# Two-layer mixer kernel: the four state-space output products placed together, ahead of the attention steps

## The chip, the cores and the metric

One core of one Trainium2 chip runs the whole program. The metric is the device time of one execution, in microseconds. Three runs of the kernel before took 3496.2, 3496.72 and 3501.81 us, so its median is 3496.72 us.

## What is computed

Two blocks follow each other, each of two layers, on 512 tokens of width 1024 in float32. The first block (MLA attention and differential attention) is not touched. In the second block every layer is: a gated feed-forward, a token mixer, a second gated feed-forward. Cut to the mixer, which the change touches, the reference is:

```python
def token_mixer(h, w_in, ...):
    u, q, k, v, f, g_a, g_b = jnp.split(h @ w_in, cuts, axis=-1)
    y_ssm = s5_ssm(u, ...)                       # 32 groups of 16 channels, 64 complex states each
    z_val, z_gate = jnp.split(jax.nn.gelu(y_ssm) @ glu_w, 2, axis=-1)
    y_a = z_val * jax.nn.sigmoid(z_gate)
    attn = forgetting_attention(q, k, v, f + forget_b)   # 8 heads of 64, causal, blocks of 128 queries
    y_b = attn @ attn_w_out
    merged = jax.nn.sigmoid(g_a) * y_a + jax.nn.sigmoid(g_b) * y_b
    return merged @ w_out
```

`s5_ssm` is a scan with diagonal complex states. Its output is the real part of C times the states, plus a skip of the input.

## The kernel before, in words

The program is written by hand, one instruction stream for each engine, with semaphores between them. `second_block` (from L1345) is a hardware loop over the two layers, so all that is said of the mixer below happens twice in an execution. Large products take float32 apart into a high and a low part and make three matmuls of 128x128 by 128x512 for each 128 of the inner dimension (`mm3`, L156 to L160). Their weights come through a ring of four slots: SP loads a block, ACT takes the high part (`hi`, L144), POOL the low part (L152). PE then uses it.

The scan is done in chunks of 8 tokens. PE injects the inputs into chunk states (L1951), DVE scans and turns them (L2640 to L2656, semaphore `states`), and then four **state-space products** make the outputs: `y_product(i)` (L1974 to L1986) makes for each of 8 groups of states three small matmuls of 64 columns, L1983 (`Mt` by `U`), L1984 (`Cr` by `Xr`) and L1985 (`Ci` by `Zi`), into one PSUM bank. The first of them waits for `states` and for `m_in`, the 32 small transfers by which SP copies the taps `Kn` into `Mt` (L1701). ACT copies each finished product to `Yc` (`take_chunk`, L2209). Once `y` 3 is read, SP writes `Yc` to memory (L1717), waits, and reads it back in another order into `ych` (L1719). From `ych`, ACT and DVE make the gelu, piece by piece, in the functions `gelu(j)` of each engine: for each of four token blocks a square on ACT (L2216), a scaling and a product on DVE (L2285, L2665), a tanh on ACT (L2219) and three operations on DVE (two under L2289 and L2285, and L2671), which end in `zh` and `zl`. The product that follows the attention reads these two.

The attention runs as 16 **steps** (`g` from 0 to 15), four query blocks for each of four pairs of heads. Step g has the query block q = g mod 4, and its row length is (q+1) times 128. In a step PE does:

- `turn_probs(2g)` and `turn_probs(2g+1)` (L1993): turns the probabilities of two heads, (q+1) transposes each, into the bank of `("t", j)`, from which ACT copies them to `PT` (L2242);
- `scores(g+2)` (L1967, L1970, L1972): the scores of two steps ahead, whose maxima DVE takes (L2675), whose exponentials ACT takes (`exps`, L2226) and which DVE scales (L2684, L2685);
- in steps 2 to 5 only: `y_product(g - 2)`;
- `gate_parts(g)`: a part of one of the gate columns 10 to 15, 6, 9 or 12 matmuls (`parts`);
- `attend(g)` (L2005): the turned probabilities by the values.

Before the steps stand `scores(0)`, `scores(1)` and the last whole gate, `gate(9)` (24 matmuls). It lies under the softmax chain of the first steps.

The eight PSUM banks are dealt out in advance by `hold(label, bank)`. The turned probabilities have bank 4 alone for the first 12 of 32 (steps 0 to 5) and banks 4 and 5 in turn after that. The four products have bank 5, gates from 10 on bank 7, the attention's output bank 6.

SP's order around this is: gates 14 and 15 of the weights, blocks 0, 1 and 2 of the merge weights, the wait for `y` 3, the writes and the read of `Yc`, merge blocks 3 to 9. ACT's order is: the exponentials 0 to 3, the tanh of gate 9 (L2188) with the high part of block 13, and then the copies, exponentials and gates of each step, with `take_chunk(g - 2)` behind the exponentials of steps 2 to 5. `gelu` begins at j = 20 on ACT and at j = 21 on DVE (j = 2g or 2g+1), so its DVE work lies in steps 10 to 14.

Of the kernel before, what the change touches and what calls it, by code (L numbers as in the profile page):

```python
# [1376 lines left out]
def second_block(nc, mem, consts, ring, bank, xT, xh, xl, l, mod_b, norm_pre,  # L1377
# [116 lines left out]
    def hold(label, b):  # L1494
        turn[label] = (b, used[b])
        used[b] += 1
# [36 lines left out]
        hold(("g", f), f % 4 if f < NFA - 2 else f - NFA + 8)  # L1533
    NI = HF * TT
    NS = NI // 2
    YS = 2
    for f in range(NFA, NF):
        hold(("g", f), 7)
    for j in range(2 * YS + 8):
        hold(("t", j), 4)  # L1540
    for i in range(4):
        hold(("y", i), 5)
    for j in range(NI):
        hold(("s", j), j % 4)
        if j >= 2 * YS + 8:
            hold(("t", j), 4 + j % 2)
    for p in range(HF // 2):
        hold(("o", p), 6)
    for m in range(KT):
# [35 lines left out]
    def wait_read(eng, label):  # L1585
        b, k = turn[label]
        eng.wait_ge(evac[b], k + 1)
# [36 lines left out]
    def _(sp):  # L1624
# [47 lines left out]
        def merge_block(i):  # L1672
            if i % 2 == 0:
                glu_block(i // 2)
            else:
                fetch(sp, ring, B_MG + i, (B_MG + i) % 4, awo[:, :, i // 2 * P:(i // 2 + 1) * P])
# [32 lines left out]
            gate(10 + i)  # L1709
        for f in (14, 15):  # L1710
            gate(f)
        for i in range(3):
            merge_block(i)
        wait_read(sp, ("y", 3))
        yv = y_dram.rearrange("(g m) (t c) -> m t g c", m=SG, t=CH)
        for t in range(CH):
            sp.dma_start(yv[:, CH - 1 - t, :, :], Yc[t * SG:(t + 1) * SG, :, :]).then_inc(s["y_out"], 16)  # L1717
        sp.wait_ge(s["y_out"], 16 * 8)
        sp.dma_start(ych[:, :, :, :].rearrange("p t s c -> p t (s c)"), y_dram.rearrange("(t p) c -> p t c", p=P)).then_inc(s["y_in"], 16)  # L1719
        for i in range(3, 10):  # L1720
            merge_block(i)
        for f in (10, 11):
            sp.wait_ge(*kept(f))
# [38 lines left out]
    def _(pe):  # L1762
# [138 lines left out]
        def gate(f, ks=range(KT)):  # L1901

            out = free(pe, ("g", f)) if 0 in ks else held(("g", f))
            wh, wl = weights(B_G + f, f % 4)
            for k in ks:
                cc = slice(k * P, k * P + P)
                last = mm3(nc, out, wh[:, cc], wl[:, cc], xh[:, k, :], xl[:, k, :], k == 0, k == KT - 1)
            if KT - 1 in ks:
                last.then_inc(ring.used, 1)
# [51 lines left out]
        def scores(g):  # L1961
            p, q = divmod(g, TT)
            n = (q + 1) * P
            out = [free(pe, ("s", 2 * g + side))[:, 0:n] for side in range(2)]
            for side in range(2):
                r = slice(side * 64, side * 64 + 64)
                nc.tensor.matmul(out[side], QT[r, p, q * P:n], KTr[r, p, 0:n], start=True, stop=False)  # L1967
            for side in range(2):
                h, r = 2 * p + side, slice(side * 64, side * 64 + H2)
                nc.tensor.matmul(out[side], pick[r, h:h + 1].broadcast_to([H2, P]), cum_hl[r, 0:n], start=False, stop=False)  # L1970
            for side in range(2):
                nc.tensor.matmul(out[side][:, q * P:n], ident_r[:, :], mask_r[:, :], start=False, stop=True).then_inc(s["scores"], 1)  # L1972

        def y_product(i):  # L1974
            if i == 0:
                pe.wait_ge(s["m_in"], 16 * 32)
                pe.wait_ge(s["states"], 4)
            out = free(pe, ("y", i))
            for g8 in range(8):
                g = 16 * (i // 2) + 2 * g8 + i % 2  # L1980
                r = slice(g % 2 * SP_, g % 2 * SP_ + SP_)
                o = out[:, g8 * NC:(g8 + 1) * NC]
                nc.tensor.matmul(o, Mt[:, g, :], U[:, g, :], start=True, stop=False)  # L1983
                nc.tensor.matmul(o, Cr[r, g // 2, 0:8, :].rearrange("p j m -> p (j m)"), Xr[r, g // 2, :], start=False, stop=False)  # L1984
                last = nc.tensor.matmul(o, Ci[r, g // 2, 0:8, :].rearrange("p j m -> p (j m)"), Zi[r, g // 2, :], start=False, stop=True)  # L1985
            last.then_inc(s["chunk_out"], 1)  # L1986

        def turn_probs(j):
            q = place(j)[1]
            pe.wait_ge(s["probs"], j + 1)  # L1990
            out = free(pe, ("t", j))
            for k in range(q + 1):
                last = nc.tensor.transpose(out[:, k * P:(k + 1) * P], PX[j % 4][:, k * P:(k + 1) * P], ident[:, :])  # L1993
            last.then_inc(s["turned"], 1)
# [14 lines left out]

        scores(0)  # L2010
        scores(1)
        gate(NFA - 1)
        for g in range(NS):
            turn_probs(2 * g)
            if g < YS + 4:
                scores(g + 2)
            turn_probs(2 * g + 1)
            if YS + 4 <= g < NS - 2:
                scores(g + 2)
            if YS <= g < YS + 4:  # L2020
                y_product(g - YS)
            gate_parts(g)
            attend(g)
        for m in range(KT):
# [16 lines left out]
    def _(act):  # L2041
# [137 lines left out]
        def gate(f):  # L2179

            act.wait_ge(ring.used, B_G + f + 1)
            if f == 5:
                act.wait_ge(s["cum_ready"], 1)
            sooner = [d for d in range(f) if f < 12 and staged[d] == staged[f]]
            if sooner:
                act.wait_ge(*kept(sooner[-1]))
            dst = buffer(f) if f < 12 else gr[(f // 2 + 1) % 2 * 2 + f % 2]
            read(nc.scalar.activation(dst[:, :], held(("g", f)), ACT.Tanh, scale=0.5), ("g", f))  # L2188
            hi(B_G + 4 + f)
            if f < 12:  # L2190
                wait_read(act, ("g", f))
                act.dma_start(g_dram[f], dst[:, :]).then_inc(kept(f)[0], 16)
# [14 lines left out]
        def take_chunk(i):  # L2207
            act.wait_ge(s["chunk_out"], i + 1)
            read(nc.scalar.activation(Yc[:, 16 * (i // 2):16 * (i // 2) + 16, :].rearrange("p (g h) c -> p h g c", h=2)[:, i % 2], held(("y", i)).rearrange("p (g c) -> p g c", g=8), ACT.Copy), ("y", i))  # L2209

        def gelu(j):

            t, what = divmod(j - 20, 2)
            if what == 0 and 0 <= t < 4:
                act.wait_ge(s["y_in"], 16)
                nc.scalar.activation(gtv[:, t, :, :], ych[:, t, :, :], ACT.Square).then_inc(s["gelu_square"], 1)  # L2216
            if what == 0 and 0 <= t - 1 < 4:
                act.wait_ge(s["gelu_arg"], t)
                nc.scalar.activation(gt[:, t - 1, :], gt[:, t - 1, :], ACT.Tanh, scale=math.sqrt(2 / math.pi)).then_inc(s["gelu_tanh"], 1)  # L2219

        def exps(j):
            n = (place(j)[1] + 1) * P
            if j >= 4:
                act.wait_ge(s["turned"], j - 3)
            act.wait_ge(s["maxima"], j + 1)
            read(nc.scalar.activation(PX[j % 4][:, 0:n], held(("s", j))[:, 0:n], ACT.Exp, bias=nmax[:, j:j + 1],  # L2226
                                      accum_out=rsum[:, j:j + 1]), ("s", j))
# [5 lines left out]
        act.wait_ge(s["states"], 4)  # L2233
        for j in range(4):
            exps(j)
        gate(NFA - 1)
        for j in range(NI):
            p, q, side, h = place(j)
            if side == q == 0 and p:
                keep_pair(p - 1)  # L2240
            act.wait_ge(s["turned"], j + 1)
            read(nc.scalar.activation(PTr[side][:, 0:q + 1, :],  # L2242
                                      held(("t", j))[:, 0:(q + 1) * P].rearrange("p (k t) -> p k t", t=P), ACT.Copy), ("t", j))
            if side:
                g = j // 2
                for i in (2 * g + 4, 2 * g + 5):
                    if i < NI:
                        exps(i)
                if YS <= g < YS + 4:
                    take_chunk(g - YS)  # L2250
                f, ks = parts[g]
                if KT - 1 in ks:
                    gate(f)
            gelu(j)
# [22 lines left out]
    def _(dve):  # L2277
# [380 lines left out]

        def gelu(j):

            t, what = divmod(j - 21, 2)
            if what == 0 and 0 <= t < 4:
                dve.wait_ge(s["gelu_square"], t + 1)
                ts(gt[:, t, :], gt[:, t, :], 0.044715, MUL, 1.0, ADD)
                V.tensor_tensor(gtv[:, t, :, :], gtv[:, t, :, :], ych[:, t, :, :], MUL).then_inc(s["gelu_arg"], 1)  # L2665
            t -= 1
            if what == 0 and 0 <= t < 4:
                dve.wait_ge(s["gelu_tanh"], t + 1)
                stt(gtv[:, t, :, :], gtv[:, t, :, :], 1.0, ych[:, t, :, :], ADD, MUL)
                ts(zh[:, t, :], gt[:, t, :], 0.5, MUL)  # L2670
                V.scalar_tensor_tensor(zl[:, t, :], gt[:, t, :], 0.5, zh[:, t, :].bitcast(F32), MUL, SUB).then_inc(s["z_split"], 1)  # L2671
# [188 lines left out]
```

## Time and profile before

| | before |
|---|---|
| median of three runs | 3496.72 us |
| the profiled execution | 3493.73 us, of which the traced span is 3492.0 us |
| PE busy | 3325.4 us, 95% of the span |
| PE weight loads busy (beside PE) | 2600.6 us, 74% |
| DVE busy | 2009.7 us, 58% |
| POOL busy | 1344.5 us, 39% |
| ACT busy | 1174.0 us, 34% |
| mean granted clock of PE | 0.964 of full speed |
| the mixer's steps 0 to 15, layer 1 | from 1619.9 to 1747.1 us of the span |
| the mixer's steps 0 to 15, layer 2 | from 2837.5 to 2963.1 us |

The busy time of an engine says how long instructions of it ran. An engine that is busy for a whole stretch may still do less in it, when its clock is granted at 0.50 (1.2 GHz in place of 2.4 GHz): the clock column of the windows view shows that. The steps of the mixer were told apart in the timeline of PE, by the first transposes (L1993) of each step.

### The profile page before, as it was taken

To read this page: it belongs to the slowest core of one execution; us is meant where nothing else is said; L and a number is where in the kernel's file an instruction comes from. 1 tells how busy PE (TensorE), PEld (TensorE's weight loads), DVE (VectorE), ACT (ScalarE), POOL (GpSimd) and SP (SyncE) were. 2 spreads that over 40 slices of the span, in tenths; PEclk is the share of its full clock that TensorE was granted. 3 is DMA by queue.
4 is the path that set the end of the run, shared out by engine and by line. 5 is a ranking of instruction groups with operands and counts; after the bars stand their busy time and mean duration, and the time that the engine had idled before them with its cause. 6 is when DMAs were issued, how large, how long until landed. Compare 5 with 4: busy or idle time off the path is not lost. (4 is left out here: it accounts for less than half of the span.)

```text
span 3492.0 us, 44582 instructions
## 1 busy us (share of the span) xinstructions
PE 3325.4 (95%) x16330; PEld 2600.6 (74%) x16330; DVE 2009.7 (58%) x2706; ACT 1174.0 (34%) x1792; POOL 1344.5 (39%) x565
## 2 busy tenths in 40 slices
PE   8999999999988999899999999789998999989997
PEld 6657787657766888787777888668887877778886
DVE  3777785876775445995465442254469944654422
ACT  3354323354323223332433222232233324332232
POOL 3302343302424446453153445344464421534453
PEclk9999999999998999999899999989999998999999
DMA  4524473424544323595142332133235951423321
GB/s 127 169 76 126 143 229 94 148 82 124 159 152 110 94 87 92 84 124 99 46 130 73 96 95 83 54 108 95 85 91 87 122 93 48 134 75 94 93 87 61
DMA packets 587986, 363.85 MB, mean 104 GB/s; under 512 B 58147, under 2 KB 537773, under 8 KB 587565
## 3 DMA queue, kind: packets, MB, share of 16 engines
q1 hardware_dynamic: 583988, 355.21, 39.4%
q10 hardware_dynamic: 3832, 6.42, 0.5%
q8 instruction: 106, 1.74, 0.2%
q14 instruction: 60, 0.48, 0.0%
HBM read 346.63 MB, written 12.58 MB: 103 GB/s over the span
## 5 line engine op out<-in xcount | busy, mean ns | idle before, releaser
L152 POOL TENSOR_TENSOR w_lo<-w_raw,w_hi 128x1024 fp32r<-128x1024 f32 (+2 forms) x552 | 1336.6, 2427 | 2100.6 <-ACT w_hi L144 2100.6
L158 PE MATMUL bank<-xh,w_lo 128*128 128x512 f32 x2432 | 981.7, 404 | 44.9 <-DVE xl L2358 25.2
L159 PE MATMUL bank<-xl,w_hi 128*128 128x512 f32 x2432 | 964.9, 397 | 0.0
L160 PE MATMUL bank<-xh,w_hi 128*128 128x512 f32 x2432 | 963.6, 396 | 0.0
L144 ACT ACTIVATE w_hi<-w_raw 128x1024 fp32r<-128x1024 f32 (+2 forms) x552 | 565.4, 1027 | 778.8 <-PE bank L160 703.9
L158 PEld LDWEIGHTS bank<-xh,w_lo 128*128 128x128 f32 x2432 | 464.5, 191 | 167.0 <-issue 41.3
L160 PEld LDWEIGHTS bank<-xh,w_hi 128*128 128x128 f32 x2432 | 464.3, 191 | 103.7
L159 PEld LDWEIGHTS bank<-xl,w_hi 128*128 128x128 f32 x2432 | 465.2, 191 | 101.9 <-issue 4.3
L158 PE MATMUL bank<-HH,w_lo 128*128 128x512 f32 x704 | 278.6, 396 | 0.0
L160 PE MATMUL bank<-HH,w_hi 128*128 128x512 f32 x704 | 278.5, 396 | 0.0
L159 PE MATMUL bank<-HL,w_hi 128*128 128x512 f32 x704 | 278.4, 395 | 0.0
L2515 DVE SCALAR_TENSOR_TENSOR HL<-th,HH 128x512 f32 x88 | 244.1, 2774 | 10.9
L2511 DVE TENSOR_TENSOR th<-th,bank 128x512 f32<-128x512 f32 x88 | 60.5, 688 | 321.5 <-PE bank L160 320.4
L2109 ACT ACTIVATE th<-bank 128x512 f32<-128x512 f32 x88 | 52.6, 598 | 391.8 <-PE bank L160 362.4
L2508 DVE SCALAR_TENSOR_TENSOR th<-th,bank 128x512 f32<-128x512 f32 x88 | 60.5, 687 | 179.1 <-ACT th L2109 179.1
L1126 DVE SCALAR_TENSOR_TENSOR macc_b_l<-m_raw_l,cs_l,macc_b_l 128x512 f32<-128x512 f32 x168 | 159.3, 948 | 4.7
L2331 DVE TENSOR_TENSOR tot_sq<-tot_sq,sqt 128x512 f32<-128x512 f32 x24 | 48.5, 2020 | 192.7 <-ACT sqt L2069 192.3
L160 PEld LDWEIGHTS bank<-HH,w_hi 128*128 128x128 f32 x704 | 132.2, 188 | 32.1
L159 PEld LDWEIGHTS bank<-HL,w_hi 128*128 128x128 f32 x704 | 132.2, 188 | 32.0
L158 PEld LDWEIGHTS bank<-HH,w_lo 128*128 128x128 f32 x704 | 132.2, 188 | 31.8
L2320 DVE TENSOR_TENSOR ycr<-y,xT 128x512 f32<-128x512 f32 x30 | 31.4, 1045 | 126.9 <-ACT y L2066 126.2
L2675 DVE TENSOR_REDUCE nm<-bank 128x1 f32<-128x128 f32 (+3 forms) x64 | 28.4, 486 | 122.8 <-PE bank L1972 122.8
(506 smaller groups left out, 4515.6 us busy)
## 6 DMA issues: line engine op xcount, KB each, us to landing
w_raw<-in_ffn_w_in_dram SPq DMA_DIRECT2D x176, 512.0 KB, 3.8
m_raw_l<-in_mod_w_dram SPq DMA_DIRECT2D x128, 512.0 KB, 5.0
w_raw<-in_w_in_dram SPq DMA_DIRECT2D x80, 512.0 KB, 4.0
w_raw<-in_mix_w_in_dram SPq DMA_DIRECT2D x64, 512.0 KB, 9.2
w_raw<-in_ffn_w_out_dram SPq DMA_DIRECT2D x64, 384.0 KB, 3.4
w_raw<-in_ffn_w_out_dram SPq DMA_DIRECT2D x64, 320.0 KB, 3.2
m_half_l<-in_mod_w_dram SPq DMA_DIRECT2D x32, 256.0 KB, 2.7
w_raw<-in_w_out_dram SPq DMA_DIRECT2D x16, 512.0 KB, 4.9
```

Source lines behind the costliest of these rows:

```text
L144: nc.scalar.activation(ring.hi[s][:, 0:width], ring.raw[s][:, 0:width], ACT.Copy).then_inc(ring.hi_done, 1)
L152: nc.gpsimd.tensor_tensor(ring.lo[s][:, 0:width], ring.raw[s][:, 0:width], ring.hi[s][:, 0:width].bitcast(F32), ALU.subtract).then_inc(rin ...
L158: nc.tensor.matmul(out, wl, xh, start=start, stop=False)
L159: nc.tensor.matmul(out, wh, xl, start=False, stop=False)
L160: return nc.tensor.matmul(out, wh, xh, start=False, stop=stop)
L1126: ins = V.scalar_tensor_tensor(macc[:, :], w, cc, macc[:, :], ALU.mult, ALU.add)
L2109: nc.scalar.activation(th[v][:, :], bank[2 * v], ACT.Tanh, scale=0.5).then_inc(s["tanh"], 1)
L2320: V.tensor_tensor(to[:, :], y[:, m, :], xT[:, m, :], MUL).then_inc(s["y_cross"], 1)
L2331: V.tensor_tensor(tot["sq"][:, :], tot["sq"][:, :], sqt[m % 2][:, :], ADD).then_inc(s["y_added"], 1)
L2508: V.scalar_tensor_tensor(t[:, :], t[:, :], 1.0, bank[2 * v], ADD, MUL).then_inc(evac[2 * v], 1)
L2511: V.tensor_tensor(t[:, :], t[:, :], bank[2 * v + 1], MUL).then_inc(evac[2 * v + 1], 1)
L2515: V.scalar_tensor_tensor(HL[:, to, :], t[:, None, :], 0.5, HH[:, to, :].bitcast(F32), MUL, SUB).then_inc(s["hidden"], 1)
```

## The change

The four products are issued one after the other, behind `scores(0)` and `scores(1)` and ahead of `gate(9)`. In each step both `turn_probs` come first and `scores(g+2)` behind them, as steps 6 to 13 had it before. The turned probabilities have banks 4 and 5 in turn in all steps, the products banks 5 and 6 in turn. ACT copies the four products behind the exponentials 0 to 3 and ahead of gate 9. SP waits for the products behind merge block 0 and fetches blocks 1 and 2 after the transfers of `Yc`. `gelu` begins two j earlier on both engines, which is one step.

```diff
@@ the banks
     NI = HF * TT
     NS = NI // 2
-    YS = 2
     for f in range(NFA, NF):
         hold(("g", f), 7)
-    for j in range(2 * YS + 8):
-        hold(("t", j), 4)
     for i in range(4):
-        hold(("y", i), 5)
+        hold(("y", i), 5 + i % 2)
     for j in range(NI):
         hold(("s", j), j % 4)
-        if j >= 2 * YS + 8:
-            hold(("t", j), 4 + j % 2)
+        hold(("t", j), 4 + j % 2)
@@ SP
-        for i in range(3):
-            merge_block(i)
-        wait_read(sp, ("y", 3))
+        merge_block(0)
+        for i in (2, 3):
+            wait_read(sp, ("y", i))
...
-        for i in range(3, 10):
+        for i in range(1, 10):
             merge_block(i)
@@ PE
         scores(0)
         scores(1)
+        for i in range(4):
+            y_product(i)
         gate(NFA - 1)
         for g in range(NS):
             turn_probs(2 * g)
-            if g < YS + 4:
+            turn_probs(2 * g + 1)
+            if g < NS - 2:
                 scores(g + 2)
-            turn_probs(2 * g + 1)
-            if YS + 4 <= g < NS - 2:
-                scores(g + 2)
-            if YS <= g < YS + 4:
-                y_product(g - YS)
             gate_parts(g)
             attend(g)
@@ ACT, gelu
-            t, what = divmod(j - 20, 2)
+            t, what = divmod(j - 18, 2)
@@ ACT
         for j in range(4):
             exps(j)
+        for i in range(4):
+            take_chunk(i)
         gate(NFA - 1)
...
-                if YS <= g < YS + 4:
-                    take_chunk(g - YS)
@@ DVE, gelu
-            t, what = divmod(j - 21, 2)
+            t, what = divmod(j - 19, 2)
```

## Rows read from the trace of the kernel before

**Rows 1.** The page, part 1: busy us, share of the span, instructions.

```profile
PE 3325.4 (95%) x16330; PEld 2600.6 (74%) x16330; DVE 2009.7 (58%) x2706; ACT 1174.0 (34%) x1792; POOL 1344.5 (39%) x565
```

**Rows 2.** Windows: steps 2 to 5 of both layers, then steps of layer 1 without products.

```profile
core 0: us, PE busy (x) PEld busy (x) DVE busy (x) ACT busy (x) POOL busy (x), PEclk, DMA share, GB/s
1629.66:1694.90 65.24, 65.24 (x316) 51.51 (x315) 8.41 (x26) 13.16 (x33) 2.36 (x1) 0.70 0.07 17
...
2847.20:2911.69 64.49, 64.49 (x317) 51.35 (x315) 8.45 (x26) 13.05 (x33) 2.35 (x1) 0.71 0.07 17
...
1706.83:1711.09 4.26, 4.26 (x25) 2.73 (x24) 2.71 (x7) 2.68 (x8) 2.39 (x1) 1.00 0.11 32
1716.05:1719.95 3.90, 3.90 (x34) 2.96 (x32) 2.38 (x6) 3.29 (x9) 0.00 (x0) 1.00 0.00 0
1719.95:1725.25 5.30, 5.30 (x43) 4.04 (x42) 3.77 (x8) 4.25 (x9) 2.40 (x1) 1.00 0.10 29
1729.52:1733.79 4.27, 4.27 (x29) 2.60 (x27) 4.13 (x8) 2.83 (x8) 0.00 (x0) 1.00 0.02 4
...
1696.50:1734.80 38.30, 38.30 (x256) 26.77 (x256) 23.46 (x58) 22.31 (x56) 6.32 (x3) 1.00 0.27 76
```

**Rows 3.** Windows over single products: first, shortest, longest and last of the eight.

```profile
1631.25:1641.59 10.34, 10.34 (x50) 8.86 (x48) 1.03 (x6) 1.19 (x5) 0.00 (x0) 0.68 0.01 2
...
2865.28:2874.44 9.16, 9.16 (x50) 7.83 (x48) 1.32 (x6) 1.51 (x5) 0.14 (x1) 0.79 0.19 57
2880.77:2891.30 10.53, 10.53 (x51) 9.00 (x49) 2.08 (x6) 1.51 (x5) 0.00 (x0) 0.66 0.01 2
2897.55:2907.89 10.34, 10.34 (x51) 8.86 (x49) 2.41 (x6) 1.84 (x5) 0.00 (x0) 0.68 0.01 2
```

**Rows 4.** Timeline of PE in the first product: start us, us, instruction; two pairs.

```profile
1632.10 0.43 PE L1983 MATMUL bank<-U,Mt 128*128 128x64 f32 x2
...
1633.05 0.43 PE L1983 MATMUL bank<-U,Mt 128*128 128x64 f32 x2
...
1638.27 0.69 PE L1983 MATMUL bank<-U,Mt 128*128 128x64 f32 x2
...
1639.93 0.69 PE L1983 MATMUL bank<-U,Mt 128*128 128x64 f32 x2
```

**Rows 5.** Windows behind products: the first, the longest and the shortest recovery of eight.

```profile
1641.59:1648.00 6.41, 6.41 (x38) 4.71 (x37) 0.71 (x2) 2.88 (x5) 1.74 (x1) 0.72 0.11 41
...
1690.99:1698.00 7.01, 7.01 (x33) 5.11 (x33) 0.49 (x2) 3.52 (x8) 2.35 (x1) 0.62 0.62 124
...
2874.44:2881.00 6.56, 6.56 (x38) 4.72 (x37) 0.97 (x2) 1.39 (x4) 0.00 (x0) 0.78 0.00 0
```

**Rows 6.** Timeline of DVE: the end of the states; of SP: the last taps.

```profile
1608.70 0.69 DVE L2656 TENSOR_TENSOR Zi<-sa,sb 128x512 f32<-128x512 f32 x1
...
1597.39 8.75 SPq L1701 DMA_DIRECT2D Mt<-Kn  x8
```

**Rows 7.** Timeline of PE in step 0: the second turned probabilities, with the idle time.

```profile
1621.97 0.30 PE L1993 MATMUL bank<-tables_sb,th 128*128 128x128 f32 x1 [0.39 <-ACT PT L2242]
```

**Rows 8.** The last steps: DVE and PE timelines, and the window of steps 14, 15.

```profile
1717.70 0.49 DVE L2675 TENSOR_REDUCE nm<-bank 128x1 f32<-128x128 f32 x2 [1.42 <-PE bank L1972]
...
1722.09 0.76 DVE L2675 TENSOR_REDUCE nm<-bank 128x1 f32<-128x256 f32 x2 [1.45 <-PE bank L1972]
1722.77 0.88 DVE L2285 TENSOR_SCALAR gt<-gt 128x512 f32<-128x512 f32 x1
...
1726.92 0.15 DVE L2684 RECIPROCAL ri<-rs 128x1 f32<-128x1 f32 x1
...
1736.93 0.51 PE L158 MATMUL bank<-xh,w_lo 128*128 128x512 f32 x1 [2.08 <-ACT gr L2188]
...
2958.18 1.25 PE L1993 MATMUL bank<-tables_sb,sqt 128*128 128x128 f32 x8 [1.28 <-DVE sqt L2685]
...
1733.79:1747.09 13.30, 11.22 (x68) 8.41 (x66) 10.74 (x15) 6.17 (x13) 2.37 (x1) 0.87 0.14 39
```

## The prediction

> **What bounds the kernel now.** I read the page first: PE is busy for 95% of the span [rows 1], so a part of the change counts only by what it does to PE's time. Next the timeline of PE, to find the 16 steps of each mixer, and then the windows view with its clock column, since a busy PE can be a slow one. The reader is to see three things there.
>
> First, steps 2 to 5, which hold the products, last 65.24 us in layer 1 and 64.49 us in layer 2 without any idle time, but at a mean clock of 0.70 and 0.71; steps 6 to 13 run busy throughout at clock 1.00 [rows 2]. Second, where the clock goes. A product's window has a mean clock of 0.66 to 0.79 [rows 3]. With two levels, 0.50 and 1.00, a mean c over d us has (2c-1) times d at full: 0.36 x 10.34 = 3.7 us in the first, and over all eight 3.4 to 5.3, mean 4.3. Each time the clock starts full, falls a few us into the product, and stays at 1.2 GHz to its end, though PE never idles. Third, it comes back only behind the product, under dense work: the time at half behind a product is 2(1-c) times d, 3.6 us in the first, 2.9 to 5.3 over the eight, mean 4.2 [rows 5].
>
> The pace of a product follows from its starts: one of its 8 groups takes 1633.05 - 1632.10 = 0.95 us at full clock and 1639.93 - 1638.27 = 1.66 us at half [rows 4]. So a whole product is 7.6 or 13.3 us.
>
> **What the change removes**, in each layer:
> - Steps 2 to 5 lose their products, and with them the falls of the clock. What is left of them has the same transposes, scores, gate part and attention as steps 10, 11, 8 and 13 (same query block, same number of gate matmuls): 3.90 + 5.30 + 4.26 + 4.27 = 17.73 us at full clock [rows 2]. Gain 65.24 - 17.73 = 47.5 us in layer 1, 64.49 - 17.73 = 46.8 us in layer 2.
> - In layer 1 the last recovery (5.3 us of half clock from 1690.99) reaches to 1696.3, 1.4 us into step 6: half of it, 0.7 us, is gained too [rows 5].
> - The wait for the single bank, 0.39 us in step 0 [rows 7], the only one of steps 0 to 5 in which PE stood still; later steps hid it behind the scores. Both layers show it: 0.4 us each.
>
> Sum: 48.6 + 47.2 = 95.8 us.
>
> **What it adds.** 32 groups back to back, behind 2 us of scores. Will they wait? DVE's last state operation ends at 1609.4, the last taps are issued by 1606.1 [rows 6], and the products would start at about 1614.4, where gate 9 starts now: no wait, and 5 us of cover for the states. The third product needs its bank read by ACT, behind four short exponentials, while the second runs: hidden. ACT's copies, 0.6 us each, are hidden under the next product too; the tanh of gate 9 sits behind them and PE does not need it.
>
> The clock is the term that decides. I take it as full for 4.3 us (the mean of the eight), which is 4.5 groups, and at half for the other 27.5, as in every product seen: 4.3 + 27.5 x 1.66 = 49.9 us. A half-clock stretch this long is not in the trace; the longest inside a product is 0.68 x 10.53 = 7.2 us [rows 3], and the clock did not turn back in it. Then gate 9 starts at half clock for 4.2 us and loses half of that, 2.1 us. Together 52.0 us, for both layers 104.0 us.
>
> The bounds from the eight: fall after 3.4 us and recovery of 5.3 us give 50.6 + 2.7 = 53.3; fall after 5.3 us and recovery of 2.9 us give 49.2 + 1.5 = 50.7. So 101.4 to 106.6 us for both layers. Grouping saves three of four recoveries, some 6 us a layer, and loses three of four first stretches at full clock, 3 x 4.5 groups at 0.71 us, some 10 us: that is why a move that looks free is not.
>
> By the Trainium skill, TensorE: Matmul & The Clock Gate, section "Why this matters for your kernels", continuous busy time is what gives the full clock. The trace does not agree: PE is busy 10.34 of 10.34 us in a product at clock 0.68 [rows 3]. What it would make of the block stands below as a rival.
>
> **Moved for nothing.** SP now stops at the products behind merge block 0 instead of block 2. Queued behind that wait are merge blocks 1 to 9, first used after step 15, and block 1 can't enter its slot before gate 9 is used anyway; about 10 us of transfers of `Yc` stand ahead of it, with 80 us left. ACT loses its four copies from steps 2 to 5. The scores now come behind both turns; this is the order of steps 6 to 13, where PE never idled [rows 2].
>
> **The last steps.** In steps 14 and 15 PE does wait: 2.08 us for ACT's read of bank 7 in both layers, and 1.28 us more for DVE in layer 2 [rows 8]. The cause is DVE, which has a gelu set of five operations, 1726.92 - 1722.77 = 4.15 us, in each of steps 11 to 13, next to the softmax. The maxima that ACT waits for come behind two full sets; with gelu a step earlier they come behind three. Against 4.15 us more stand DVE's idle times of 1.42 and 1.45 us [rows 8] that can take some of it: 1.3 us later, so PE waits 1.3 us longer for bank 7. After it DVE has less left, so layer 2's 1.28 us go. Net +1.3 in layer 1, 0 in layer 2. Bounds: all loss of the last two steps gone (in layer 1 2.08 us idle and, at mean clock 0.87, 0.13 x 13.30 = 1.7 us of slow clock; in layer 2 2.08 + 1.28 us: together -7.1), or twice the delay (+2.6).
>
> **Sum.** 104.0 - 95.8 + 1.3 = +9.5 us. The profiled execution would go from 3493.7 to 3503.2; against the median of 3496.7 it is 3506.2. I say 3506. The bounds are 101.4 - 95.8 - 7.1 = -1.5 and 106.6 - 95.8 + 2.6 = +13.4.
>
> **The rivals.**
> - *The clock holds or returns inside the block (faster).* PE would have no gap in the block, and a long stretch of small matmuls might be treated otherwise than a short one. At full clock the block takes 32 x 0.95 = 30.4 us and gate 9 loses nothing: 60.8 - 95.8 + 1.3 = -33.7 us, 3463. Each us at half that is done at full saves 1 - 0.95/1.66 = 0.43 us, so of the two blocks' 91 us at half 22 us must turn for a sum below zero and 38 us for a gain of 0.2%. Against it: the clock fell in eight products of eight and rose in none. This is the outcome by the page's rule named above. Chance 0.08.
> - *Gelu's earlier start clears the last steps (no change).* The products are ready long before, so nothing but DVE's queue holds gelu. If its idle times take all of the moved work and the gates' waits end, the 7.1 us come back: 9.5 - 1.3 - 7.1 = +1.1, 3498. Against it: the idle adds up to 2.9 us beside 4.15. Chance 0.10.
> - *The cover was needed (slower still).* The products gave each of steps 2 to 5 about 10 us for the chain scores, maxima, exponentials, scaling. If each short step now waits 1 us, 8 us are added: 3514. Steps 6 to 13 have the same chain and no wait. Chance 0.07.
> - *The change does not take effect* can't be: the order of the streams is fixed by hand.
>
> **The numbers.** The forecast has 0.75. A difference of 0.2%, 7 us, is about what a measurement of this kernel can tell from none. Of the forecast's own spread (+6 to +13, with where the clock falls) some 0.22 lies within it and 0.53 above. Faster 0.08, same 0.22 + 0.10 = 0.32, slower 0.53 + 0.07 = 0.60. The range holds the forecast with its bounds, the second rival and most of the third: 3494 to 3512; the first is left out.
>
> **What would show it.** Right: in the windows view, one stretch of 49 to 51 us with the products at mean clock near 0.54, gate 9 of about 8 us, steps 2 to 5 in 18 us at clock 1.00, no idle in steps 0 to 13, and a wait for bank 7 of over 3 us in step 14. Wrong: a clock of 1.00 in the middle of the block, a stall of PE at the first or third product, waits of L1993 in steps 2 to 5, or a step 14 without a wait.

## The result, and the profile after

The changed kernel took 3509.68 us (median of nine runs, 3505.0 to 3514.0) against 3496.72 us before. The ratio is 1.0036, with a 95% interval from 1.0027 to 1.0044: slower by 0.36%, some 13 us. 3506 was forecast, with a range of 3494 to 3512. Nine runs of the kernel before, on the same chips, went from 3495.2 to 3501.8, so a gap of 13 us is clear of what single executions scatter.

The line numbers of the changed kernel are 4 to 6 lower from the attention on: L1979 to L1981 are the products (L1983 to L1985 before), L1989 the turned probabilities, L2001 the attention, L2673 DVE's `ol`, L2182 ACT's tanh of a gate.

The page of the profiled execution after the change, first lines and the clock's row (40 equal slices):

```profile
span 3509.1 us, 44584 instructions
...
PE 3338.0 (95%) x16330; PEld 2613.8 (74%) x16330; DVE 2014.3 (57%) x2706; ACT 1172.1 (33%) x1792; POOL 1341.9 (38%) x565
...
PEclk9999999999998999997999999899999979999998
```

PE's share of the span is as before [rows 1], its busy time 12.6 us longer at the same 16330 matmuls. The two slices at 7 hold the two blocks of products.

The windows view of the changed kernel: the blocks of both layers, then gate 9 behind each, then steps 2 to 5 of both layers, then steps 12 to 15 of both. Columns as in [rows 2].

```profile
1614.89:1665.58 50.69, 50.69 (x195) 43.52 (x194) 3.44 (x10) 3.28 (x11) 2.27 (x1) 0.53 0.13 33
2839.26:2889.22 49.96, 49.96 (x194) 42.89 (x194) 3.44 (x10) 3.27 (x11) 2.26 (x1) 0.54 0.14 32
1665.58:1672.86 7.28, 7.28 (x25) 5.80 (x25) 0.00 (x0) 0.60 (x1) 0.00 (x0) 0.75 0.61 101
2889.22:2897.32 8.10, 8.10 (x25) 6.39 (x25) 0.00 (x0) 0.60 (x1) 0.00 (x0) 0.67 0.63 106
...
1682.01:1699.75 17.74, 17.74 (x124) 12.33 (x122) 7.74 (x24) 9.34 (x26) 2.38 (x1) 1.00 0.15 49
2906.49:2924.23 17.74, 17.74 (x124) 12.33 (x123) 7.75 (x24) 9.33 (x26) 2.38 (x1) 1.00 0.14 46
1729.45:1753.98 24.53, 19.89 (x117) 13.74 (x115) 17.70 (x32) 11.55 (x28) 2.46 (x1) 0.93 0.10 31
2953.93:2978.33 24.40, 19.88 (x118) 13.67 (x116) 17.58 (x32) 11.53 (x28) 2.46 (x1) 0.93 0.10 31
```

Three readings. The blocks are 50.7 and 50.0 us long without an idle moment, at a clock of 0.53 and 0.54, that is at 1.2 GHz for all but the first 3.2 and 4.1 us. Steps 2 to 5 take 17.74 us at full clock instead of 65.24 and 64.49 [rows 2]. And steps 12 to 15 have 4.6 us of idle time (24.53 less 19.89 busy). The same steps took 21.84 and 21.76 us before:

```profile
1725.25:1747.09 21.84, 19.76 (x117) 13.75 (x115) 19.00 (x33) 11.85 (x26) 2.37 (x1) 0.92 0.10 30
2941.38:2963.14 21.76, 18.40 (x117) 12.59 (x115) 19.06 (x33) 11.97 (x26) 2.40 (x1) 1.00 0.10 31
```

In layer 1 the extra time is 2.6 us of waiting. In layer 2 it is 1.2 us of waiting and 1.5 us of slower work: there the clock was 1.00 in these steps before and is 0.93 now.

The moment of the fall in the block is seen in the pace, in the timeline of PE after the change (start, us, instruction): the third group of the first product still takes 0.95 us, and from 1618.05 on the same instructions take half as long again and more.

```profile
1616.74 0.43 PE L1979 MATMUL bank<-U,Mt 128*128 128x64 f32 x2
...
1617.69 0.43 PE L1979 MATMUL bank<-U,Mt 128*128 128x64 f32 x2
1618.05 0.69 PE L1980 MATMUL bank<-Xr,Cr 64*128 64x64 f32 x2
```

And the waits of PE in steps 12 to 15 of layer 1 after the change (engine, what waited, for what: us, times, longest):

```profile
PE bank L158 <- ACT gr L2182: 2.1, 1, 2.1
PE bank L2001 <- DVE ol L2673: 2.0, 1, 2.0
PE bank L1989 <- DVE th L2679: 0.5, 1, 0.5
```

The first is the wait of step 14 that was there before [rows 8], and it is no longer than it was. The second is new: in step 12 the first attention of a pair of heads needs bank 6, from which DVE still has to take the low part of the pair before.

The balance for each mixer, from the scores 0 to the end of step 15: 134.6 and 133.1 us before, 141.0 and 140.9 after, together 14.2 us more. The code outside the mixers is the same; its time differed by 2.9 us between the two profiled executions, and the medians differ by 13.0.

### The profile page after: what moved, and what is told of

It reads as the page before. It is cut to its first block and busy times, and to the rows that moved or that the text cites. A ratio compares the mean times of both kernels' runs of the same rounds, so it can differ in the third digit from the quotient of the medians.

```text
span 3509.1 us, 44584 instructions
## 1 busy us (share of the span) xinstructions
PE 3338.0 (95%) x16330; PEld 2613.8 (74%) x16330; DVE 2014.3 (57%) x2706; ACT 1172.1 (33%) x1792; POOL 1341.9 (38%) x565
```

## The experiments

All ran beside the kernel before on the same chip; a ratio is to its runs. The chips differ between the experiments, and the kernel before had a median of 3494.6 to 3496.3 us on them. So two variants are best compared by their ratios (the changed kernel has 1.0036), or by the time of their two mixers in the profiled executions, which is given as "mixers": 267.7 us in sum for the kernel before and 281.9 us for the changed one.

### Gelu's place: two single edits and one relief

The first takes the changed kernel and puts gelu back:

```diff
-            t, what = divmod(j - 18, 2)
+            t, what = divmod(j - 20, 2)      # ACT
-            t, what = divmod(j - 19, 2)
+            t, what = divmod(j - 21, 2)      # DVE
```

> The changed kernel with gelu back at j = 20 (ACT) and 21 (DVE). Theory A (gelu one step earlier piles a third full DVE set ahead of the releases of banks 6 and 7 in steps 12 and 14): the 5.3 us that steps 12 to 15 lost in both layers come back, about 3504 against 3509.7, and the wait of the attention in step 12 (2.0 us) goes. Rival B (steps 12 to 15 are late because of SP or ACT, not of gelu's place): 3509 to 3510, the wait stays.

Measured: 3504.1 us, ratio 1.0021 (1.0010 to 1.0031). Mixers 273.3 us. Steps 12 to 15 of layer 1 are back at the time they had before (its two waits there, 2.1 and 1.3 us, are those that layer 2 had before):

```profile
1729.20:1750.96 21.76, 18.40 (x118) 12.60 (x116) 19.06 (x33) 11.96 (x26) 2.40 (x1) 1.00 0.11 32
```

The second makes the opposite edit in the kernel before, 20 and 21 to 18 and 19, and no other.

> The kernel before with gelu one step earlier and nothing else changed. Theory A: plus 5 us, about 3502, with a wait of 2 us in the attention of step 12. Rival B: 3497, no wait there.

Measured: 3501.2 us, ratio 1.0014 (1.0004 to 1.0025). The waits of PE in its steps 12 to 15 (layer 1), where before there was only the second of them, of 2.1 us:

```profile
PE bank L2005 <- DVE ol L2679: 1.9, 1, 1.9
PE bank L158 <- ACT gr L2188: 1.2, 1, 1.2
```

So the same edit costs about 5 us in either kernel, forwards and backwards (the interval of the second run alone leaves 1.4 to 8.7 us), and the new wait of step 12 comes and goes with it. The mechanism is DVE's queue. In the changed kernel's timeline of DVE, ACT has copied bank 6 by 1731.2, but `ol` starts at 1734.70, behind a full gelu set and the scalings:

```profile
1733.17 0.69 DVE L2665 SCALAR_TENSOR_TENSOR zl<-gt,zh 128x512 fp32r<-128x512 f32 x1
1733.78 0.16 DVE L2678 RECIPROCAL ri<-rs 128x1 f32<-128x1 f32 x1
...
1734.70 0.68 DVE L2673 TENSOR_TENSOR ol<-bank,oh 128x512 fp32r<-128x512 f32 x1
```

The third uses what the change makes possible: the outputs are there long before step 5, so gelu can begin early and be sparse.

```diff
-            t, what = divmod(j - 18, 2)
+            t, what = divmod(j - 10, 4)      # ACT
-            t, what = divmod(j - 19, 2)
+            t, what = divmod(j - 11, 4)      # DVE
```

> The changed kernel with gelu from j = 10 (ACT) and 11 (DVE) on, one token block in every two steps instead of one in each. Theory A: DVE is never more than one set behind, the waits of steps 12 and 14 and the slow clock behind them go: about 5.5 us less in each layer, 3498 to 3500. Rival B: 3509 to 3510.

Measured: 3499.3 us, ratio 1.0017 (1.0008 to 1.0026). That is less than the changed kernel by 10 us as the medians stand, by some 7 us by the two ratios, and by 10.8 us in the mixers (271.1 us). The waits of its steps 8 to 15 in layer 1 are these two; the wait for ACT's tanh has gone:

```profile
PE bank L2001 <- DVE ol L2673: 0.5, 1, 0.5
PE bank L2001 <- ACT PT L2238: 0.4, 1, 0.4
```

That is theory A. It also shows what is left: with steps 12 to 15 cleared, better than in the kernel before (0.9 us of waits against 2.1 and 3.4), the kernel is still 0.17% slower. That loss is in the block.

### The tanh of gate 14 ahead of the exponentials

In step 13 ACT waits for DVE's maxima while bank 7 is ready to be read. The edit reads it first:

```diff
             if side:
                 g = j // 2
+                if g == 13:
+                    gate(14)
                 for i in (2 * g + 4, 2 * g + 5):
...
-                if KT - 1 in ks:
+                if KT - 1 in ks and g != 13:
                     gate(f)
```

> The changed kernel with the same edit. Theory A2: the 2.08 us of step 14 go in both layers and the slow clock behind them, the waits of step 12 (2.0) and of the first turn of step 14 (0.5) stay: 3503 to 3506 against 3509.7. Rival: the wait moves to the turns of step 15, because DVE scales them late in this kernel: 3508 to 3510.

Measured: 3503.6 us, ratio 1.0022 (1.0012 to 1.0033). PE's waits in steps 12 to 15 of layer 1:

```profile
PE bank L2001 <- DVE ol L2675: 1.9, 1, 1.9
PE bank L1989 <- DVE sqt L2681: 1.3, 1, 1.3
PE bank L1989 <- DVE th L2681: 0.5, 1, 0.5
```

Both theories have a part: the 2.08 us are gone, and 1.3 us stand in their place at the turns of step 15, where DVE is late. The gain is 6 us by the medians, 5 us by the ratios and 5.9 us in the mixers (276.0 us), within what theory A2 asked for. More of it is clock than waiting: in layer 1 steps 12 to 15 took 2.5 us less than in the changed kernel, of which the waits make 0.9 us (3.7 us against 4.6), and the clock was 1.00 in place of 0.93.

```profile
1732.06:1754.04 21.98, 18.26 (x117) 12.57 (x115) 17.08 (x32) 11.75 (x28) 2.41 (x1) 1.00 0.12 34
```

### The banks alone

The kernel before with `turn_probs(2g)`, `turn_probs(2g+1)`, `scores(g+2)` in this order in all steps, the turned probabilities in banks 4 and 5 in turn, the products where they were (bank 5).

> The kernel before with two banks for turned probabilities in all steps and both turns ahead of the scores, products in their old place. By the prediction's terms only the 0.4 us wait of step 0 goes in each layer: -0.8 us, 3496. Rival: with both turns together the copies by ACT cover each other better and some of the work moves under the products: up to -4 us.

Measured: 3497.5 us, ratio 1.0003 (0.9993 to 1.0013). The interval holds the forecast of -0.8 us and a slower kernel by 0.1%; it excludes the rival's -4 us. The wait of step 0 is gone from the trace in both layers. The part of the change that deals with the banks and the order of turns and scores neither gains nor costs anything that can be measured in the whole.

### What the products cost, by leaving seven of eight groups out

The same edit in both kernels:

```diff
-            for g8 in range(8):
+            for g8 in range(1):
```

> The kernel before with one of the eight groups of each product; seven of eight groups of the state-space outputs are left out. By the prediction's terms the products and their slow clock cost 95.8 us, and the groups left in cost 4 x 0.95 us a layer at full clock: 3496 - 95.8 + 7.6 = 3408. Rival (the products also covered something that then waits): over 3415.

Measured: 3412.7 us, ratio 0.9758 (0.9740 to 0.9777). Steps 2 to 5 of layer 1 took 21.44 us with all of it at full clock:

```profile
1630.51:1651.95 21.44, 21.44 (x148) 15.54 (x147) 8.43 (x26) 12.11 (x32) 2.36 (x1) 1.00 0.12 38
```

That is, within 0.1 us, the 17.74 us of after the change and four groups of 0.95 us: the clock is full throughout, and no wait came in place of the products. The two mixers together are 87.4 us shorter than before (90.05 and 90.2 us), where the prediction's terms gave 88.2. The whole is only 83 us shorter, 80 us in the profiled execution. Most of the rest, 5.0 us, lies between the two mixers: in that stretch, whose code is the same, PE is at half clock for 47.8 us while it mostly waits, and for 37.6 us in the kernel before:

```profile
2206.90:2254.70 47.80, 17.47 (x100) 11.63 (x101) 24.48 (x39) 13.02 (x19) 10.22 (x4) 0.50 0.41 98
```

```profile
2252.70:2290.30 37.60, 10.74 (x82) 6.58 (x82) 18.04 (x32) 10.97 (x17) 8.93 (x4) 0.50 0.41 98
```

Why the low stretch is longer here stays open.

> The changed kernel with one of the eight groups of each product, the same work left out. The block and its slow clock cost 104 us by the prediction: 3509.7 - 104 + 7.6 = 3413, that is the run above plus about 5 for gelu's earlier place and minus 1 for the second bank. Rival F (a block-sized loss that the prediction has not named, as slower steps 2 to 5): more than 8 us above the run above.

Measured: 3420.2 us, ratio 0.9782 (0.9767 to 0.9797), 7.5 us above the run before it, between theory and rival (8.4 us by the two ratios, so the times alone do not exclude the rival). The mixers are 94.1 us each, 8.0 more than in that run in sum. The trace places them: the waits of gelu's earlier place are there as before (1.9 and 0.5 us beside the 2.1), and gate 9 takes 7.2 us here instead of 5.6. Behind the 4 us of small matmuls the clock is at half from 1617.2 to 1620.6; behind the scores alone, in the kernel before, it was not.

```profile
1616.37:1623.57 7.20, 7.20 (x25) 5.70 (x25) 0.00 (x0) 0.60 (x1) 0.00 (x0) 0.76 0.71 139
```

Steps 2 to 5 take 17.74 us, so rival F is not needed.

### Dense matmuls between the groups

If small matmuls alone bring the clock down, dense ones among them should hold it. The first try has too few: the 24 matmuls of gate 9 in eight parts among the 32 groups of the block.

```diff
-        for i in range(4):
-            y_product(i)
-        gate(NFA - 1)
+        for k in range(KT):
+            gate(NFA - 1, [k])
+            y_product(k // 2, 4 * (k % 2), 4 * (k % 2) + 4)
```

(`y_product(i, first, end)` makes groups `first` to `end - 1` and signals at 8.)

> The changed kernel with gate 9 mixed into the block: three of its 24 matmuls ahead of each half product of four groups. Theory C with dense matmuls too few (0.7 us of dense in 4.5 us): the clock falls all the same, and without the dense 5.6 us behind the block it comes back later, in steps 0 and 1: 3508 to 3515. Rival E (any dense matmul every few us holds the clock): block and gate in 36 us in place of 59, 3465.

Measured: 3523.9 us, ratio 1.0084 (1.0070 to 1.0098), 14 us slower than the changed kernel (17 us by the ratios). The mixed block lasts from 1619.93 to 1680.27. The windows: the dense matmuls and the scores ahead of it, most of the block, and its last four groups with the beginning of step 0.

```profile
1614.50:1619.00 4.50, 4.50 (x26) 3.43 (x24) 0.50 (x2) 0.84 (x2) 2.73 (x1) 1.00 1.00 79
1619.00:1674.50 55.50, 55.50 (x203) 46.74 (x204) 3.91 (x12) 4.21 (x12) 2.36 (x1) 0.54 0.14 40
1674.50:1682.00 7.50, 7.50 (x30) 6.05 (x30) 0.00 (x0) 1.62 (x3) 0.00 (x0) 0.50 0.00 1
```

The clock fell all the same. All dense matmuls of gate 9 but the first three then ran at half, and with no dense stretch behind the block it came back only in step 0. The loss is larger than the 5 us that were expected at most. The mixers take 289.4 us, 7.5 more than in the changed kernel. The other 8.5 us of the profiled execution lie where the code is the same, 5.0 ahead of the first mixer and 3.8 between the two, with 0.3 less behind them, and their cause stays open.

The second try starts from the kernel before and gives each of steps 0 to 7 one half product, one or two groups behind each three matmuls of the gate. The parts of the gates in these steps have six or nine matmuls, the half products four groups. The turned probabilities then have bank 4 alone up to step 7.

```diff
+            if g < 8:
+                f, ks = parts[g]
+                ks, at = list(ks), 4 * (g % 2)
+                for i, k in enumerate(ks):
+                    gate(f, [k])
+                    to = 4 * (g % 2) + 4 * (i + 1) // len(ks)
+                    if to > at:
+                        y_product(g // 2, at, to)
+                    at = to
+            else:
+                gate_parts(g)
```

> The kernel before with each product cut in two halves of four groups, one half in each of steps 0 to 7, its groups one or two at a time between the gate's matmuls. Theory C (the clock falls when small matmuls run alone for some us; dense ones between them hold it): all products at full clock, about 17 us less in each layer, 3463. Rival D (what counts is how much of the time is dense on a longer mean, and the mix has less than a step has): the clock falls in steps 0 to 7 as a whole, then all of these steps run at half, slower than before, 3510 or more.

Measured: 3480.8 us, ratio 0.9966 (0.9943 to 0.9989), so faster than both kernels. Against the kernel before it is 16 us by the medians and 12 by the ratio, in place of the expected 33. In the profiled execution steps 0 to 7 of both layers ran at full clock:

```profile
1619.35:1687.79 68.44, 67.37 (x449) 53.55 (x448) 16.84 (x49) 22.98 (x60) 7.09 (x3) 1.00 0.10 31
2823.25:2892.00 68.75, 67.68 (x451) 53.78 (x449) 16.83 (x49) 23.19 (x61) 7.09 (x3) 1.00 0.11 31
```

Two things ate a part. Its runs scatter from 3472 to 3520 us, far more than those of any other kernel here, and the profiled execution is the fastest (3471.7). The mean granted clock was 0.973 in the fastest run, 0.962 in the one of 3502.9 us and 0.957 in the one of 3520.4. So the slower ones did lose the clock; in which steps was not seen. And the products end two steps later, so that gelu's read came late. ACT's timeline, and PE's wait for it in step 10 (3.9 us here, 5.0 in layer 2):

```profile
1702.50 1.12 ACT L2225 ACTIVATE gt<-ych 128x512 f32<-128x512 f32 x1 [4.41 <-DMA ych<-y_scratch]
```

```profile
1704.08 0.88 PE L2006 MATMUL bank<-PT,VT 128*64 128x128 f32 x12 [3.90 <-ACT PT L2251]
```

The third try removes that: product 0 goes a group at a time behind each three matmuls of gate 9, products 1 to 3 in halves into steps 0 to 5.

```diff
-        gate(NFA - 1)
+        for k in range(KT):
+            gate(NFA - 1, [k])
+            y_product(0, k, k + 1)
...
-            if YS <= g < YS + 4:
-                y_product(g - YS)
-            gate_parts(g)
+            if g < 6:
...
+                        y_product(g // 2 + 1, at, to)
```

> As the spread kernel, but two steps sooner: product 0 goes a group at a time behind each three matmuls of gate 9, the halves of products 1 to 3 into steps 0 to 5. Theory C: the clock stays full in all of it, and the read of the reordered outputs ends before step 10, so the 3.9 and 5.0 us that the attention of step 10 waited in the spread kernel go, with the slow clock behind them: 7 to 10 us less than it, some 3470. Rival: what held the clock was the longer mean of the steps, and gate 9 with a third less of dense time per us drops it at once: 3480 or more.

Measured: 3463.0 us, ratio 0.9900 (0.9885 to 0.9915). This is 33 us faster than the kernel before and 47 us faster than the changed one, with the same matmuls, and the mixers take 236.4 us. It is 18 us less than the spread kernel by the medians, where 7 to 10 were expected; the mixers are 8.3 us shorter in the profiled executions, of which the spread kernel's is its fastest and this one's its slowest. The windows of layer 1: steps 0 and 1, steps 2 and 3, steps 4 and 5.

```profile
1637.50:1653.93 16.43, 16.43 (x101) 12.57 (x101) 4.70 (x12) 5.75 (x15) 2.36 (x1) 1.00 0.10 33
1653.93:1673.38 19.45, 19.45 (x124) 15.99 (x122) 2.99 (x12) 6.04 (x16) 2.34 (x1) 0.82 0.13 42
1673.38:1689.09 15.71, 15.71 (x99) 12.01 (x97) 5.40 (x13) 4.97 (x14) 0.00 (x0) 1.00 0.00 1
```

Its pace in the mix, from the timeline of PE: three dense matmuls and one group in 1.66 us (1625.92 to 1627.58), as 0.7 and 0.95 us at full clock make. The window of this stretch, below, has clock 1.00.

```profile
1624.33 0.45 PE L158 MATMUL bank<-xh,w_lo 128*128 128x512 f32 x1
...
1625.08 0.33 PE L1983 MATMUL bank<-U,Mt 128*128 128x64 f32 x2
...
1625.92 0.50 PE L158 MATMUL bank<-xh,w_lo 128*128 128x512 f32 x1
...
1627.58 0.50 PE L158 MATMUL bank<-xh,w_lo 128*128 128x512 f32 x1
```

```profile
1614.30:1637.50 23.20, 23.20 (x125) 18.84 (x123) 8.86 (x17) 5.45 (x14) 6.82 (x3) 1.00 0.66 131
```

The clock is not safe even so: in steps 2 and 3 it was at 0.82, so it fell once for some 7 us, and once in layer 2 as well. The profiled execution took 3473.9 us, the slowest of its runs (3457.6 at best).

Two edits on top of this version brought nothing more. Gelu in three j for each block, from 17 and 18 on:

> The kernel of the run above with gelu from j = 17 (ACT) and 18 (DVE), one token block in every three j instead of two. Theory A: the waits of steps 14 and 15 shrink, 2 to 5 us less than the run above, some 3467. Rival: DVE's last set moves to the end of step 15 and the product behind it waits: no gain.

Measured: 3464.8 us, ratio 0.9912 (0.9895 to 0.9929): no gain, the 2.08 us of step 14 are still there. And the tanh of gate 14 first, as above:

> The spread-sooner kernel with ACT's tanh of gate 14 ahead of the exponentials 30 and 31 in step 13, which wait for DVE's maxima anyway. Theory A2 (the 2.08 us wait of step 14 is ACT standing behind DVE's late maxima with bank 7 unread): the wait goes, and the slow clock behind it: 2 to 3.5 us less in each layer, about 3457 against 3463. Rival: DVE's late scaling of the last probabilities is the bound, and the wait only moves to step 15: 3461 to 3463.

Measured: 3462.5 us, ratio 0.9909 (0.9895 to 0.9923): no gain. The 2.08 us are gone here too, but PE waits for ACT in step 14 and for DVE in step 15 instead:

```profile
PE bank L2006 <- ACT PT L2253: 2.4, 1, 2.4
PE bank L1994 <- DVE sqt L2700: 0.8, 1, 0.8
```

The rival held in this version, where the same edit had gained 5 to 6 us in the changed kernel. In the profiled executions of these two the clock fell beside the products in layer 2 alone.

## Why the prediction was right, point by point

- **Steps 2 to 5 without products.** 17.73 us at full clock forecast, 17.74 measured in both layers. Taking the steps of the same composition elsewhere in the same trace as the price [rows 2] was exact, and no cover was missed: rival three falls with it.
- **The block.** 49.9 us forecast, 50.7 and 50.0 measured, at clock 0.53 and 0.54. The clock fell after 3.2 and 4.1 us (4.3 forecast, 3.4 to 5.3 as bounds). The extrapolation from eight stretches of at most 7 us at half clock [rows 3] to one of 46 to 48 held. The first rival falls, and the trace does not agree with the rule of the Trainium skill (TensorE: Matmul & The Clock Gate, "Why this matters for your kernels") that continuous work gives the full clock: PE was busy for 50.69 of 50.69 us and had the full clock for less than a tenth of them.
- **Gate 9.** It was to lose 2.1 us. It took 7.28 and 8.10 us against 5.6, so 1.7 and 2.5.
- **The first bank wait.** Steps 0 and 1 were to gain 0.4 us and gained 0.6 (9.15 us against 9.74 in layer 1). Step 6 and those up to 11 gained 0.65 us in layer 1, for 0.7 forecast.
- **The last steps.** This is the term that was wrong, in size and in mechanism. Forecast were +1.3 us in layer 1 and 0 in layer 2, with twice the delay (+2.6) as the upper bound; measured are +2.7 and +2.6, together twice that bound. The 1.3 us were to come as a longer wait for bank 7, over 3 us in step 14, with no idle time in steps 0 to 13. Neither sign came true: the wait for bank 7 stayed at 2.1 us, and PE stood still for 2.0 us in step 12. The delay of DVE was followed only to the maxima 30 and 31. On the way it passes DVE's `ol`, which holds bank 6 back from the attention of step 12. That wait of 2 us was named nowhere in the prediction; it was not in the trace before because gelu's sets began a step later. The 0.5 us at the first turn of step 14 come from the same queue. The 1.28 us of layer 2 did go, as forecast, but the clock of these steps fell from 1.00 to 0.93 there, which cost 1.5 us and was no term of the sum.

Sum of the forecast terms: +9.5. With the measured last steps in their place (+5.3 for +1.3) and the blocks and gates as they came out (+0.9), less 0.3 at the banks, it is 14.1, and the mixers show 14.2. That is above the forecast's upper bound of +13.4; the medians differ by 13.0, so the range held with little to spare. The chance of 0.60 for slower was on the right side; the second rival, that gelu's move would clear the last steps, was the opposite of what it did.

## What to carry to other kernels

Count the time of small matmuls at the clock they bring about, and ask what stands next to them. Here the same 96 matmuls of 64 columns a layer cost least when each was placed beside dense matmuls, more in four lumps, more again in one; and a few dense ones among many small ones are lost at half clock themselves. When work is moved on an engine that seems half idle (DVE, 57% of the span), walk its queue through the steps in which it lands, to every buffer that it releases on the way: five microseconds went there by a shift of one step, and 7 to 11 came back when the same work was spread.

## What the runs showed of the hardware

- The clock stayed at 1.2 GHz for 46 to 48 us under uninterrupted fp32 matmuls of 64 columns, each with its weight load, and for over 55 us when three dense matmuls stood ahead of every four groups of them. Whether the few columns, the number type or the weight loads make the difference to the dense ones was not separated. The clock held at 2.4 GHz through eight whole steps of both layers in the profiled spread kernel, where three dense matmuls stood ahead of every one or two groups; in the version two steps sooner it fell once in each layer, for some 7 us.
- The kernels that mix the two scatter more: the spread one ran between 3472 and 3520 us, where the kernel before keeps within 3488 and 3507 on the same chip. The slower runs of the spread one have the lower mean clock (0.957 at 3520 us, 0.973 at 3472). What decides in a single execution was not settled.
